# Where the scan's running sums start: relative to the chunk's middle instead of its first token

## The diff under test

The first half of each chunk is summed (`mids`, 16 tokens up to the middle) and taken from the chunk's first logarithm, so that the scan itself gives sums relative to the middle, straight into `ex`. Sums measured from the chunk's start are made from `mids` for the per-chunk factors alone. The clamp becomes a minimum with exp(80) inside the products with queries and keys. `f - 1`, which was the first operation of the key product, is made on ScalarE into a new tile `km`.

```diff
-        g, cum, ex = sb("s_g", [P, W]), sb("s_cum", [P, W]), sb("s_ex", [P, W])
+        g, km, ex = sb("s_g", [P, W]), sb("s_km", [P, W]), sb("s_ex", [P, W])
-        ends = one("s_ends", [P, 2, HEADS, CPT])
+        ends, mids = one("s_ends", [P, 2, HEADS, CPT]), one("s_mids", [P, 2, HEADS, CPT])
-        MID, LAST = (15, 16), (31, 0)
+        MOST = math.exp(80.0)
+        FIRST, LAST = (0, 31), (31, 0)
...
 (ScalarE, exps)
+                        nc.scalar.activation(km[r][:], f_in[r][:, u], ACT.Copy, bias=-1.0)
                         nc.scalar.activation(e1[r][:], ex[r][:], ACT.Exp)
                         nc.scalar.activation(e2[r][:], ex[r][:], ACT.Exp, scale=-1.0).then_inc(e_ready[r], 1)
...
 (VectorE, sums)
                     for r in range(2):
                         dve.wait_ge(g_ready[r], s + 1)
-                        nc.vector.tensor_tensor_scan(rev(r, cum[r]), rev(r, reset[r]), rev(r, g[r]), 0.0, ALU.mult, ALU.add)
+                        c = chunks(g[r])
+                        half = c[:, :, :, 0:16] if r == 0 else c[:, :, ::-1, 16:32]
+                        nc.vector.tensor_reduce(mids[:, r], half, AX.X, ALU.add)
+                    dve.drain()
+                    for r in range(2):
+                        nc.vector.tensor_tensor(at(g[r], FIRST[r], r), at(g[r], FIRST[r], r), mids[:, r], ALU.subtract)
+                    dve.drain()
+                    for r in range(2):
+                        dve.wait_ge(e_ready[r], s + 1)
+                        nc.vector.tensor_tensor_scan(rev(r, ex[r]), rev(r, reset[r]), rev(r, g[r]), 0.0, ALU.mult, ALU.add
+                                                     ).then_inc(cum_ready[r], 1)
                     dve.drain()
 
 (VectorE, exponents)
-                    for r in range(2):
-                        dve.wait_ge(e_ready[r], s + 1)
-                        mid = cum[r][:].rearrange("p (n c) -> p n c", c=CHUNK)[:, :, MID[r]]
-                        nc.vector.tensor_tensor(per_chunk(ex[r][:]), per_chunk(cum[r][:]), wide(mid), ALU.subtract)
...
                     for r in range(2):
-                        nc.vector.tensor_tensor(lm[:, r], at(cum[r], LAST[r], r), at(cum[r], MID[r], r), ALU.subtract)
-                        nc.vector.tensor_copy(ends[:, r], at(cum[r], LAST[r], r))
-                    dve.drain()
-                    for r in range(2):
-
-                        nc.vector.tensor_scalar(ex[r][:], ex[r][:], 80.0, -80.0, ALU.min, ALU.max).then_inc(cum_ready[r], 1)
+                        nc.vector.tensor_copy(lm[:, r], at(ex[r], LAST[r], r))
+                    dve.drain()
+                    nc.vector.tensor_tensor(ends[:], mids[:], lm[:], ALU.add)
                     X = cross(sx)
+                    for r in range(2):
+                        nc.vector.tensor_tensor(X[:, r, :, 0:7:3], mids[:, r, :, 1:CPT], lm[:, r, :, 0:3], ALU.add)
+                    dve.drain()
                     nc.vector.tensor_tensor_scan(sx[:, IN:IN + 32], head0[:], ends[:].rearrange("p r h c -> p (r h c)"), 0.0, ALU.mult, ALU.add)
-                    for r in range(2):
-                        nc.vector.tensor_tensor(X[:, r, :, 0:7:3], at(cum[r], MID[r], r, 1, CPT), lm[:, r, :, 0:3], ALU.add)
                     dve.drain()
...
 (VectorE, queries_keys)
-                        nc.vector.tensor_tensor(qt[r][:], q_in[r][:, u], e1[r][:], ALU.mult)
-                        nc.vector.scalar_tensor_tensor(kt[r][:], f_in[r][:, u], 1.0, e2[r][:], ALU.subtract, ALU.mult
-                                                       ).then_inc(qk_ready[r], 1)
+                        nc.vector.scalar_tensor_tensor(qt[r][:], e1[r][:], MOST, q_in[r][:, u], ALU.min, ALU.mult)
+                        nc.vector.scalar_tensor_tensor(kt[r][:], e2[r][:], MOST, km[r][:], ALU.min, ALU.mult).then_inc(qk_ready[r], 1)
```

More of the change, by code:

```diff
@@ L23 @@
+import math
 from contextlib import ExitStack
@@ L672, in stage_scan @@
         o_all = keep["o_all"]
-        MID, LAST = (15, 16), (31, 0)
+        MOST = math.exp(80.0)
+        FIRST, LAST = (0, 31), (31, 0)
         place = lambda r, c: c if r == 0 else CPT - 1 - c
         chunks = lambda t: t[:].rearrange("p (h c i) -> p h c i", h=HEADS, i=CHUNK)
-        per_chunk = lambda t: t.rearrange("p (n c) -> p n c", c=CHUNK)
-        wide = lambda t: t.unsqueeze(2).to_broadcast([P, 16, CHUNK])
         def at(t, pos, r, c0=0, c1=CPT):
@@ L858, in exponents @@
                     for r in range(2):
-                        nc.vector.tensor_tensor(lm[:, r], at(cum[r], LAST[r], r), at(cum[r], MID[r], r), ALU.subtract)
-                        nc.vector.tensor_copy(ends[:, r], at(cum[r], LAST[r], r))
+                        nc.vector.tensor_copy(lm[:, r], at(ex[r], LAST[r], r))
                     dve.drain()
+                    nc.vector.tensor_tensor(ends[:], mids[:], lm[:], ALU.add)
+                    X = cross(sx)
                     for r in range(2):
-                        nc.vector.tensor_scalar(ex[r][:], ex[r][:], 80.0, -80.0, ALU.min, ALU.max).then_inc(cum_ready[r], 1)
-                    X = cross(sx)
+                        nc.vector.tensor_tensor(X[:, r, :, 0:7:3], mids[:, r, :, 1:CPT], lm[:, r, :, 0:3], ALU.add)
+                    dve.drain()
                     nc.vector.tensor_tensor_scan(sx[:, IN:IN + 32], head0[:], ends[:].rearrange("p r h c -> p (r h c)"), 0.0, ALU.mult, ALU.add)
-                    for r in range(2):
-                        nc.vector.tensor_tensor(X[:, r, :, 0:7:3], at(cum[r], MID[r], r, 1, CPT), lm[:, r, :, 0:3], ALU.add)
                     dve.drain()
```

## The computation

```python
cum = jnp.cumsum(gc, axis=2)                     # inside a chunk of 32
diff = cum[:, :, :, None, :] - cum[:, :, None, :, :]
decay = jnp.exp(jnp.where(lower, diff, -jnp.inf))
scores = jnp.einsum('bhtk,bhtsk,bhsk->bhts', qc, decay, kc)
o = einsum(scores, vc) + einsum(qc * jnp.exp(cum), S)
last = cum[:, :, -1:, :]
S = jnp.exp(last)[..., None] * S + einsum(kc * jnp.exp(last - cum), vc)
```

## The kernel as it stood

| what | value |
|---|---|
| median of 3 runs | 5011.43 us (5004.62 to 5015.81) |
| the profiled execution, its own time | 5010.03 us |
| its span in the profile | 5008.2 us |
| TensorE busy over the span | 88% |
| VectorE, ScalarE, GpSimd busy over the span | 50%, 38%, 22% |

### One profiled run, no edit

The page is one execution under the profiler, slowest core; times in us unless marked ns, Lnnn a source line. Parts: engine busy times, 40 slices in busy tenths (PEclk is TensorE's granted clock), DMA queues, the critical chain, the costliest instruction groups (busy, mean ns, idle before and its releaser), DMA issues. The chain is left out here.

```text
span 5008.2 us, 99062 instructions
## 1 busy us (share of the span) xinstructions
PE 4423.9 (88%) x38679; PEld 2770.5 (55%) x38680; DVE 2503.7 (50%) x3140; ACT 1918.5 (38%) x2234; POOL 1080.3 (22%) x1067
## 2 busy tenths in 40 slices
PE   5999999976655999589999999999999999999992
PEld 3444454436643676355566665655655655656561
DVE  4361000009974565646553546664566545445545
ACT  5121122215442121235443445554555545444542
POOL 1000000006640000012222223332222222222223
PEclk7999999987867999699999999999999999999996
DMA  7211221123335433446553547765577646444646
GB/s 278 70 69 68 77 82 68 72 73 97 88 86 186 143 125 101 170 137 222 181 171 89 185 137 238 240 215 164 179 239 241 205 145 225 136 136 156 212 113 247
DMA packets 260390, 759.54 MB, mean 152 GB/s; under 512 B 40096, under 2 KB 125152, under 8 KB 206912
## 3 DMA queue, kind: packets, MB, share of 16 engines
q1 hardware_dynamic: 209056, 595.27, 33.9%
q0 software_dynamic: 48512, 151.28, 12.1%
q10 hardware_dynamic: 2592, 9.44, 0.5%
HBM read 623.50 MB, written 132.42 MB: 151 GB/s over the span
## 5 line engine op out<-in xcount | busy, mean ns | idle before, releaser
L2039 PE MATMUL e_pg<-e_w1a_h,e_xT 128*64 128x512 f16 x5088 | 811.1, 389 | 105.0 <-issue 47.4
L2039 PE MATMUL e_po<-e_w2h,e_aT 128*64 128x512 f16 x5088 | 788.0, 379 | 10.6 <-ACT e_aT L1908 10.6
L2039 PE MATMUL e_pg<-e_w1b_h,e_xT 128*64 128x512 f16 x5088 | 786.8, 379 | 0.0
L1868 POOL DMA_INDIRECT ffn<-e_out,e_dcur x159 | 325.2, 2045 | 1214.7 <-ACT e_out L1919 1040.1
L2039 PEld LDWEIGHTS e_pg<-e_w1a_h,e_xT 128*64 128x64 f16 x5088 | 344.6, 113 | 335.6 <-issue 140.5
L596 PE MATMUL p_acc<-hT_hi,p_wh 128*128 128x512 f16 (+1 forms) x1440 | 516.9, 359 | 9.3 <-DVE p_wl L487 9.3
L2039 PE MATMUL e_pg<-e_w1a_l,e_xT 128*64 128x512 f16 x2544 | 524.3, 388 | 0.0
L597 PE MATMUL p_acc<-hT_lo,p_wh 128*128 128x512 f16 (+1 forms) x1440 | 516.8, 359 | 0.0
L598 PE MATMUL p_acc<-hT_hi,p_wl 128*128 128x512 f16 (+1 forms) x1440 | 516.6, 359 | 0.0
L2039 PE MATMUL e_po<-e_w2l,e_aT 128*64 128x512 f16 x2544 | 512.9, 379 | 0.0
L2039 PE MATMUL e_pg<-e_w1b_l,e_xT 128*64 128x512 f16 x2544 | 512.3, 379 | 0.0
(11 more groups left out here) (310 smaller groups left out, 6973.2 us busy)
## 6 DMA issues: line engine op xcount, KB each, us to landing
e_raw<-w_gate_up SPq DMA_DIRECT2D x256, 1024.0 KB, 7.5
e_raw<-w_down SPq DMA_DIRECT2D x128, 1024.0 KB, 9.5
proj<-p_ob POOLq DMA_DIRECT2D x32, 1152.0 KB, 4.7
m_w<-w_ada SPq DMA_DIRECT2D x12, 2048.0 KB, 12.3
p_raw<-w_in SPq DMA_DIRECT2D x36, 512.0 KB, 4.3
g_sg<-proj SPq DMA_DIRECT2D x9, 2048.0 KB, 11.5
e_bias<-b_gate_up SPq DMA_DIRECT2D x64, 256.0 KB, 9.0
n_x<-x SPq DMA_DIRECT2D x18, 512.0 KB, 12.4
```

The costliest lines, as they stand in the source:

```text
L1868: pool.indirect_dma_start(ffn_rows, bass.IndirectOffsetOnAxis(ap=dcur[:], axis=0), out[:], None, compute_op=ALU.add).then_inc(out_done, 16)
L2039: mm = nc.tensor.matmul(to[HALF[h]], stationary(q), w(h), start=on, stop=off)
```

## Measured

Faster: a run takes 0.53% less time than it did.

| what | before | after |
|---|---|---|
| median | 5011.68 us (4 runs, 5004.62 to 5015.81) | 4984.0 us (4 runs, 4978.16 to 4990.56) |
| ratio, 95% interval | | 0.9947 (0.9929 to 0.9964) |
| span of the profiled execution | 5008.2 us | 4983.9 us |
| one step of the scan | 17.19 us | 15.40 us |
| last output copy of the scan starts at | 1443.5 us | 1412.9 us |

What follows compares the result with a forecast made beforehand. VectorE, busy 16.79 of 17.18 us, was taken to set each scan step. About 4.9 us out less 2.0 us in gave net 2.9 us, times 18 steps 52 us: 4960 us, range 4943 to 4978.

Steps and rivals of the forecast that it cites:

- its 2.9 us a step, 52 us in all: Scan stage, 18 steps: 4.9 us leave VectorE's step, 2.0 us come in; nearly the whole net 2.9 us should show.
- VectorE sets the pace of the scan, and would still do so after the change: Scan step: VectorE busy 16.79 of 17.18 us; about 4.64 us, TensorE's idle wait, can go before another ring binds.
- the two removed passes are worth 2 x 1.26 and 2 x 0.81 us, 4.1 in all: VectorE's scan step: dropping the subtraction of the middle (2 x 1.26 us) and the clamp (2 x 0.81) saves 4.1 us.
- The copies, reductions and small subtractions cost 2.0 us and bring 0.8.: VectorE's scan step: reductions, small subtractions and drains add 2.0 us; cheaper 16-element operations save 0.65, one dropped copy 0.16.
- Nothing else in the program changes: Outside the scan stage: no other change; the experts' stage, the longest, keeps its time.
- ScalarE has room for two more passes, without a further table load: Scan step: ScalarE, over 8 us free, takes two more 0.61 us passes; existing copies run without a table load.
- the microsecond that was forecast: Scan step: ScalarE, with two table loads of 1.28 us, ends about a microsecond ahead of VectorE's next need.
- The slower ending: Scan: ScalarE's new copy forces four more 1.28 us loads; step about 18.3 us, kernel 5031 us; slower given 0.02.

## Looking back

### Why the prediction was wrong

**The main cause.** The change made the step of the scan 1.79 us shorter, 17.19 to 15.40 us, and the kernel 27.7 us. Only 0.52 us of that is less work for VectorE: with GpSimd's products left out of the loop the old order took 11.75 us a step and the new one 11.23. The other 1.27 us are less waiting between VectorE and GpSimd, 5.44 (17.19 - 11.75) against 4.17 us (15.40 - 11.23). The forecast had the direction right and the size not: its 2.9 us a step, 52 us in all, took durations from a stage where both engines hold each other up as if they were work.

**VectorE sets the pace of the scan, and would still do so after the change.** Right. TensorE waited 4.64 us a step for VectorE's masked copy before and 3.93 after, and the step was filled by VectorE (14.71 of 15.40 us).

**The step that failed: the two removed passes are worth 2 x 1.26 and 2 x 0.81 us, 4.1 in all.** With the clamp alone put back into the changed kernel the step grew by 0.73 us; with a subtraction of the same shape alone put back it grew by 1.26 us; that adds up to 2.0 us (the two were not put back together). Without GpSimd's products the same instructions took 0.42 and 0.69 us each instead of 0.81 and 1.26, and the pairs 0.76 and 1.30 us. The rest of their rows was waiting for a GpSimd product, and that waiting did not leave with them: with either pass back VectorE waited 4.1 us a step, as without it (16.13 less 11.23 and 0.76, or 16.66 less 11.23 and 1.30, against 4.17). The sum was 2.1 us too high here. The trace of the kernel before holds the lower price: in the pass ahead of the loop, before GpSimd's first product at 1134.09 us, its two subtractions and its two clamps ran like this:

```profile
1129.04 1.29 DVE L854 TENSOR_TENSOR s_ex<-s_cum 128x512 f32<-128x512 f32 x2
1130.78 0.76 DVE L864 TENSOR_SCALAR s_ex<-s_ex 128x512 f32<-128x512 f32 x2
```

**The copies, reductions and small subtractions cost 2.0 us and bring 0.8.** Wrong the other way. The reductions took 0.41 us each as estimated, with some luck, since the estimate lay between rows of other operations, one of them half waiting; the small subtractions took 0.23 us instead of 0.3 to 0.5. The sum also took one small copy out where two go, 0.16 us. If the two passes are worth 2.0 us, all the rest cost 0.2 us of the step (2.0 less 1.79) where I had 1.2. It was not cheap as work: the pairs put back take 2.06 us by themselves and the whole change saves 0.52, so the rest adds about 1.5 us of work, and nearly as much waiting, 1.27 us, goes. Part of that is shown: the reductions alone, added to the kernel before, took 0.65 us of work and lengthened the step by only 0.16. In the kernel before, GpSimd's first key product lasted 3.10 us, behind the last query and key product and the first scan of VectorE. With the reductions there it ended 1.0 us after the first of them had started, 2.03 us in all, and the two key products took 3.96 us instead of 5.02. The rest, that the 16-element subtractions and their drains hold the first scan back until the second key product has started (1.07 us instead of 1.96, 3.06 for the two in the changed kernel), is argued from the timeline and was not tried alone; nor is the 1.27 us split further.

**Nothing else in the program changes.** Wrong already on VectorE. The scans grew from 1.60 to 1.78 us each, and two factor operations over 32 and 8 numbers from 0.19 and 0.17 to about 0.93 and 1.06 us in a step of the loop, because they now fall together with GpSimd's query products; another that had fallen there (0.88 us) shrank to 0.26. Taking the two long ones out of the overlap, with all work kept, made them 0.19 and 0.17 us and yet the step 15.80 instead of 15.40 us: the operations that then overlapped took the waiting over. The experts' stage did not keep its time either, 2799.3 instead of 2788.9 us in the two profiles, and that is more than the 6.3 us by which these two spans gained less than the scan (24.3 against 30.6 us); no run shows why.

**ScalarE has room for two more passes, without a further table load.** Right. They took 0.63 us each, its loads stayed two a step, and VectorE's products waited for its exponentials 0.3 us in the whole stage. The room was larger than the microsecond that was forecast: in one step of the changed kernel the last exponential ended at 1301.97 us and VectorE's first query product started at 1304.74. The slower ending rested on a table load for the new copy; none came. Its price was also too high as busy time: 8.48 us with two passes of 0.61 and four loads of 1.28 is 14.8 us a step, not 18.3.

**How the two engines wait.** In the changed kernel two VectorE operations that started inside a GpSimd product ended with it (0.93 and 1.06 us beside two products of 2.05 us together), and in the kernel before a GpSimd product that started inside a query product of VectorE lasted 3.10 us instead of 1.04, while that query product and the two VectorE operations behind it followed one another at full speed. The reduction with its one input took 0.41 us in both surroundings. One input is not enough, though: the clamp, with one, waited, and so did the copies of 16 numbers, 0.94 us for two beside GpSimd and 0.26 without. The Trainium skill, page "SBUF — State Buffer", section "Who interferes with whom", says that VectorE and GpSimd share a pair of ports that is locked for a whole instruction, that a VectorE instruction with two inputs there contends with a GpSimd one that reads there, that a single-source `tensor_scalar` can contend in its two-port mode and that `tensor_reduce` on trn2 never does. This case's traces agree on the three operations: 0.69 us without GpSimd's products against 1.26 with them for the subtraction of two inputs, 0.42 against 0.81 us for the clamp, which is a `tensor_scalar`, and 0.41 both times for the reduction. They show that the engines wait for one another; that the ports are what they wait for, no run here can tell.

### What to carry to other kernels

Price a VectorE pass by its duration where GpSimd is idle (here the pass ahead of the loop showed it in the same trace), not by its row in a stage where both engines work; the difference was waiting here, and it stayed when the pass went. Where GpSimd has a solid block of products to make, shifting three small operations of VectorE only changed which ones waited; the waiting fell when an operation that does not wait, here the reduction, ran beside the block. An operation on a handful of numbers that lasts as long as one on 512 is the sign to look at the other engine's timeline.

### What was not expected of the hardware

- VectorE's waiting for GpSimd was 4.1 to 4.2 us a step in three versions of the changed kernel (as it is, with the clamp, with the subtraction), for VectorE work of 11.2 to 12.5 us; another order of the same work changed it, to 4.6 us (15.80 - 11.23) with three small factor operations moved behind the state update.
- 0.65 us of reductions, added to the kernel before, cost 0.16 us of the step.
- Taking GpSimd's products out shortened a step by 4.2 to 5.4 us though VectorE was busy nearly all of the time before: an engine busy 98% of a step held a third of waiting (5.4 of 16.8 us, kernel before). TensorE's granted clock was then 1.00 in the window, its upper level of 2.4 GHz, and its wait for the masked copy 1.2 to 1.8 us a step; with GpSimd's products the clock was 0.79 to 0.94 and that wait 3.1 to 5.1 us.
